# The sample-state inputs of a Mamba-2 layer made one slot sooner, in a two-layer decoder step on one Trainium2 core

### What does this kernel compute?

```python
wts = cb[..., None] * decay * dtc[:, None]
y = jnp.einsum('btsgr,bsgrp->btgrp', wts, xc)
y = y + jnp.einsum('btgn,bgrpn->btgrp', Cc, hs) * jnp.exp(acum)[..., None]
to_end = jnp.exp(acum[:, -1:] - acum) * dtc
hs = jnp.exp(acum[:, -1])[..., None, None] * hs + jnp.einsum('bsgr,bsgrp,bsgn->bgrpn', to_end, xc, Bc)
```

### Which lines change?

GpSimd gets a step `b_first`, called at the head of each slot. It makes `b_xw` for pair k in slots 1, 2, 4, 6 instead of 1, 3, 5, 7, ahead of the slot's copies and fill, as soon as the pair before has been used up (`b_yst`); in slots 1, 3, 5, 7 it also issues the next load of `b_sT` there, ahead of copies and fill. ScalarE's two copies of `b_xw` into `b_x3` and VectorE's subtraction move with it: for pairs 1 to 3 they stand in the even slot before, ScalarE's behind the copy of the prompt's state and ahead of the square, VectorE's behind the state adds. For pair 0 they stay where they were. In the last group TensorE's mix 0 goes ahead of the first output chunk.

```diff
             for j in range(10):
+                if j == 0:
+                    b_mix(Count(7), 1, 0)
                 if j < C_PART:
                     out_chunk(Count(C_BIN + 96 + j), N_BIN, j, Count(ED_BIN + 2 * KT + 2 * j), *b_out, range(4, 12),
                               b_glo if j == 0 else None, range(21, 29))
-                b_mix(Count(7), 1, j)
+                if j > 0:
+                    b_mix(Count(7), 1, j)
...
+            def samples_high(n):
+                wait(act, b_xwr, n.plus(1))
+                A(b_x3[0:TS, :], b_xw[0:TS, 2, :], ACT.Copy)
+                A(b_x3[TS:2 * TS, :], b_xw[0:TS, 2, :], ACT.Copy).then_inc(b_xhigh, 1)
...
                     A(b_dec[:], b_dec[:], ACT.Exp, scale=-1.0).then_inc(b_dexp, 1)
-                    wait(act, b_xwr, u.times(4).plus(k + 1))
-                    A(b_x3[0:TS, :], b_xw[0:TS, 2, :], ACT.Copy)
-                    A(b_x3[TS:2 * TS, :], b_xw[0:TS, 2, :], ACT.Copy).then_inc(b_xhigh, 1)
+                    if k == 0:
+                        samples_high(n)
...
                     A(b_sp[:], ps[:, M3, 0:P], ACT.Copy).then_inc(b_spr, 1)
+                    if k < 3:
+                        samples_high(n.plus(1))
                     wait(act, b_yg, n.plus(1))
...
+            def samples_low(n):
+                wait(dve, b_xhigh, n.plus(1))
+                TT(b_x3[2 * TS:3 * TS, :], b_xw[0:TS, 2, :], b_x3[0:TS, :].bitcast(F32), ALU.subtract).then_inc(b_xlow, 1)
...
                     TT(b_dec[:], b_dec[:], b_cb[:].unsqueeze(1).to_broadcast([P, 2, SC]), ALU.mult).then_inc(b_wts, 1)
-                    wait(dve, b_xhigh, n.plus(1))
-                    TT(b_x3[2 * TS:3 * TS, :], b_xw[0:TS, 2, :], b_x3[0:TS, :].bitcast(F32), ALU.subtract).then_inc(b_xlow, 1)
+                    if j == 2:
+                        samples_low(n)
...
                         TT(s, s, ps[:, M0 + half, :].rearrange("p (b n) -> p b n", b=4), ALU.add).then_inc(b_sadd, 1)
+                    if k < 3:
+                        samples_low(n.plus(1))
...
+            def b_first(u, j):
+
+                if j in (1, 2, 4, 6):
+                    k = j // 2
+                    n, uv, ch = u.times(4).plus(k), u.value, slice(k * P, (k + 1) * P)
+                    until(b_xs_out, u.plus(1))
+                    until(b_yst, n.times(2))
+                    for b in range(3):
+                        w = P if b < 2 else TS
+                        m = G.tensor_tensor(b_xw[0:w, b, :].rearrange("p (h e) -> p h e", e=64),
+                                            b_xdt[0:w, b, ch].rearrange("p (h e) -> p h e", e=64),
+                                            b_end[0:w, uv, b, 2 * k:2 * k + 2].unsqueeze(2).to_broadcast([w, 2, 64]), ALU.mult)
+                    m.then_inc(b_xwr, 1)
+                if j in (1, 3, 5, 7):
+                    k = (j - 1) // 2
+                    n = u.times(4).plus(k)
+                    if not (u.base == B_GROUPS - 1 and k == 3):
+                        until(b_yraw, n.plus(1))
+                        load_state(n.plus(1))
...
                 for j in range(10):
+                    if mixed is not None:
+                        b_first(mixed, j)
                     b_post(u, p, j)
...
             for j in range(10):
+                b_first(Count(7), j - 1)
                 b_mix(Count(7), 1, j)
```

More of the change, by code:

```diff
@@ L1688, in b_post @@
                     pool.dma_start(o["bconv"][u.value], b_new[:]).then_inc(b_new_out, 16)
+            def b_first(u, j):
[16 more added lines that the diff above has]
+                        load_state(n.plus(1))
             def b_mix(u, p, j):
-                uv = u.value
                 def select(k):
@@ L1706, in b_mix @@
                     n = u.times(4).plus(k)
[L1707 to L1718, removed]
                     if k < 3:
```

### What did one profiled run look like?

One profiled execution on the slowest core, in us unless ns is written; L12 is line 12 of the kernel. 1 busy time (PEld: TensorE's weight loads), 2 busy tenths in 40 slices (PEclk: granted clock), 3 DMA queues, 4 the chain that ended last, 5 costly groups with the idle time before them and its releaser, 6 DMA issues.

```text
span 3309.7 us, 63483 instructions
## 1 busy us (share of the span) xinstructions
PE 3126.7 (94%) x23228; PEld 3056.7 (92%) x23228; DVE 2109.6 (64%) x3130; ACT 1337.5 (40%) x1741; POOL 908.0 (27%) x1139
## 2 busy tenths in 40 slices
PE   7999999999999999998888888988899999999997
PEld 7999999999999999988788887987799999999997
DVE  5655567676457775567775676676677774476744
ACT  5333335444334444443443343343354443344432
POOL 2110113322012331224541443343432320023221
PEclk9999999999999999999898999999899999999999
DMA  5455454444454444535444444444544445544444
GB/s 202 156 185 180 154 178 166 165 165 150 162 173 165 164 153 165 181 131 195 159 155 164 159 168 160 162 175 160 181 158 164 161 154 165 176 165 165 157 158 143
DMA packets 91404, 545.86 MB, mean 165 GB/s; under 512 B 11688, under 2 KB 12528, under 8 KB 43904
## 3 DMA queue, kind: packets, MB, share of 16 engines
q1 hardware_dynamic: 71872, 466.98, 41.7%
q0 software_dynamic: 19392, 76.98, 6.3%
HBM read 510.92 MB, written 32.99 MB: 164 GB/s over the span
## 4 chain that ended last, share of the span: by engine, by line
PE 74%; DVE 7%; issue 6%; ACT 4%; POOL 4%; DMA 3%; DVEq 0%; POOLq 0%; ACTq 0%; SPq 0%
PE ps L407 24%; PE ps L409 23%; PE ps L408 23%; PE ps L414 3%; ACT w_hi L702 2%; DMA b_s<-b_s_in 2%; POOL b_s L1726 1%; POOL b_xw L1715 1%; DVE b_u L1407 1%; DVE w_lo L1047 1%; DVE b_s L1478 1%; DVE b_u L1409 1%; DVE b_u L1405 1%; POOL b_new L1681 0%; DVE work L1489 0%
## 5 line engine op out<-in xcount | busy, mean ns | idle before, releaser
L407 PE MATMUL ps<-hn_hi,w_hi 128*128 128x288 f32 x4896 | 1475.8, 301 | 30.2 <-DVE w_lo L1047 16.8
L408 PE MATMUL ps<-hn_lo,w_hi 128*128 128x288 f32 x4896 | 1459.4, 298 | 0.0
L409 PE MATMUL ps<-hn_hi,w_lo 128*128 128x288 f32 x4896 | 1454.1, 297 | 0.0
L1047 DVE TENSOR_TENSOR w_lo<-w_raw,w_hi 128x2048 fp32r<-128x2048 f32 (+1 forms) x482 | 1027.8, 2132 | 567.9 <-ACT w_hi L702 567.9
L702 ACT ACTIVATE w_hi<-w_raw 128x2048 fp32r<-128x2048 f32 (+1 forms) x482 | 857.9, 1780 | 1056.9 <-PE ps L409 1047.0
L407 PEld LDWEIGHTS ps<-hn_hi,w_hi 128*128 128x128 f32 x4896 | 934.6, 191 | 41.5 <-issue 22.3
L409 PEld LDWEIGHTS ps<-hn_hi,w_lo 128*128 128x128 f32 x4896 | 936.4, 191 | 0.0
L408 PEld LDWEIGHTS ps<-hn_lo,w_hi 128*128 128x128 f32 x4896 | 935.3, 191 | 1.0
L1644 POOL COPY f_new<-f_pad 128x2 f32 x176 | 238.5, 1355 | 1074.0 <-ACT f_u L879 1074.0
L407 PE MATMUL ps<-act_hi,w_hi 128*128 128x288 f32 x1408 | 413.8, 294 | 5.0 <-DVE w_lo L1047 4.7
L408 PE MATMUL ps<-act_lo,w_hi 128*128 128x288 f32 x1408 | 415.4, 295 | 0.0
(11 more groups left out here) (286 smaller groups left out, 3247.8 us busy)
## 6 DMA issues: line engine op xcount, KB each, us to landing
w_raw<-wf_up_in SPq DMA_DIRECT2D x176, 1024.0 KB, 4.9
w_raw<-wf_down_in SPq DMA_DIRECT2D x128, 704.0 KB, 4.0
w_raw<-wb_in_in SPq DMA_DIRECT2D x80, 1024.0 KB, 4.9
w_raw<-wa_in_in SPq DMA_DIRECT2D x48, 1024.0 KB, 4.9
w_raw<-wb_out_in SPq DMA_DIRECT2D x32, 1024.0 KB, 4.9
w_raw<-wa_out_in SPq DMA_DIRECT2D x16, 1024.0 KB, 4.9
b_sT<-b_sT_in POOLq DMA_DIRECT2D x32, 512.0 KB, 5.1
b_s<-b_s_in POOLq DMA_DIRECT2D x32, 512.0 KB, 5.5
```

What stands on the lines that cost most here:

```text
L407: nc.tensor.matmul(out, w_hi[:, s, col], hi[:, t, :], start=first and k == 0, stop=False)
L408: nc.tensor.matmul(out, w_hi[:, s, col], lo[:, t, :], start=False, stop=False)
L409: m = nc.tensor.matmul(out, w_lo[:, s, col], hi[:, t, :], start=False, stop=end)
L1047: TT(w_lo[:, s, 0:cols], w_raw[:, s, 0:cols], w_hi[:, s, 0:cols].bitcast(F32), ALU.subtract).then_inc(w_low, 1)
```

### How long did it take before?

| | us |
|---|---|
| median of 3 runs (lowest to highest) | 3312.91 (3312.38 to 3314.21) |
| the profiled execution | 3311.35 |
| its span, first to last instruction | 3309.7 |
| TensorE busy | 3126.7 (94%) |
| VectorE busy | 2109.6 (64%) |
| ScalarE busy | 1337.5 (40%) |
| GpSimd busy | 908.0 (27%) |

### Did it help?

Run time went down by 1.5%.

The changed kernel takes 3262.15 us (median of 4 runs, 3260.42 to 3264.96) against 3313.56 us for the kernel before on the same chip (4 runs, 3312.38 to 3314.44): a ratio of 0.9845, 95% interval 0.9834 to 0.9857, or 51 us less. The forecast was 37 us less, 3276 us, with a range from 3254 to 3302. The profiled execution took 3262.68 us, span 3261.1: 48.7 us less than the one before.

The account below looks back on a forecast made before the run. The prediction took GpSimd's order, a loop through `b_xw`, `b_s`'s load and decay, as the bound. Pairs gain 0.7+1.0+2.9 = 4.6 us per stretch, 32 over seven, plus 5 in the tail: 37 us, 3276 us, range 3254 to 3302.

Parts of the forecast that it names:

- Load at W+1.45: GpSimd, ordinary pair: `b_s` load issued 1.45 us after W, the end of VectorE's weights; some 0.8 us sooner.
- rival B: GpSimd shut out through all three VectorE taps: load at W+2.45, gain 19 us, 3294 us; chance 0.2.
- D: Slower: new `b_x3` wait ahead of the taps, load later than W+2.8; 16 us slower, 3329 us; chance 0.07.
- Decay of 1.9 us: GpSimd's decay of `b_s`, no longer meeting `w_lo`, runs W+7.3 to W+9.2, lasting 1.9 us instead of 3.0.
- third pair: Two more DMA issues before the load, at W+2.5; state adds end W+10.7 instead of W+14.8; 2.9 us, mean group.
- The landing: `b_s` load, issue to data there: kept at 5.8 us, so a sooner issue lands equally sooner.
- second pairs: State adds done at W+10.8, the following subtraction at W+11.7 where the adds ended at W+12.76: 1.0 us gained.
- nobody waits: `b_sT` load, issued before GpSimd's copies, a slot ahead of its use: claimed to keep no engine waiting.
- first pair: First pair of each group: subtraction stays behind the weights, 0.3 us more before the taps; gain 0.7 us.
- a side branch: TensorE's 40.4 us wait for `b_x3`, taken as beside GpSimd's loop, so the price was worked out on the loop.
- The new wait: Even slot, VectorE's subtraction behind the state adds waits for `b_xw` and ScalarE's copies: about 0.6 us, counted in full.
- The tail: Behind the last group: mix 0 moved ahead 2.1 us, last decay wait gone 3 us; 5 us, between 3 and 5.5.

Follow-up runs that it names:

- Run 3: Kernel before, sample rows copied from `b_xdt` instead of `b_xw`, so ScalarE and VectorE no longer wait for the products (samples' state update unweighted): 3281.24 us.
- run 1: Changed kernel with only the load of `b_sT` put back at its old place, directly ahead of the load of `b_s`: 3291.85 us.
- run 4: Changed kernel with the load of `b_sT` and the sample copies and subtraction at their old places, products still sooner: 3285.44 us.
- run 7: Changed kernel with the sample copies and their subtraction back at their old place behind the weights, GpSimd's order as changed: 3254.82 us.
- run 5: Changed kernel with the load of `b_sT` back directly ahead of `b_s`'s, but bringing only one eighth (64 KB for 512 KB): 3272.06 us.
- run 8: Changed kernel with the load of `b_sT` ahead of the first pair's products instead of behind them: 3259.87 us.
- run 11: Kernel before with only TensorE's order in the tail changed, mix 0 ahead of the first output chunk: 3309.57 us.
- run 2: Kernel before with only the load of `b_sT` moved to the head of the slot before; products and copies stay: 3299.33 us.

### Why was the prediction right, and where its size was off?

The direction, the place and the range held. Step by step, by its own parts:

**Load and decay.** Load at W+1.45: 1.36 in the followed pair, 1.37 in the mean, so rival B (W+2.45) and D (later than W+2.8) fell. That the figure agrees is luck in part: read from the earlier trace rows, GpSimd's first copy was to end at W+0.05, right behind the weights; it ended at W+0.52, behind the first tap, and the steps from there to the load took 0.84 us for the 1.4 forecast. Decay of 1.9 us, clear of `w_lo`: 2.0, with the last quarter of a microsecond of `w_lo` beside it. Run 3 shows by itself what it is worth that the two do not meet. The rivals' own sums run from the load to the end of the subtraction in 10.0 us where the forecast's takes 10.2; with 10.2, B ends at W+12.65 and D's turning point is W+2.6, which changes no verdict.

In the third pair the load left at W+2.30 for W+2.5.

**The landing was the mis-sized term.** The sum let the load leave 0.8 us sooner and kept 5.8 us from issue to landing (the followed pair's; the mean of seven is 5.39). It measured 4.6 in the followed pair and 4.80 in the mean. That 1.0 us times seven second pairs is 7 of the 9 us by which the stretches beat the forecast, if the adds follow one for one: they came at W+9.73 for the forecast W+10.8. The step that failed is the one from "the load issued then, some 0.8 sooner" to a landing 0.8 sooner, with `b_sT`, for which "nobody waits", counted only as half a microsecond of GpSimd's queue. The runs show the reverse in these pairs. The sooner issue gives next to nothing (runs 1 and 4, the changed kernel and run 7, compared under run 5). What gives is that `b_s` no longer stands behind 512 KB of `b_sT`: it is there at W+6.17 in the mean where it was at W+7.62, 1.45 us sooner for the 0.8 forecast. Had `b_sT` stayed, the landing would have been 6.3 to 6.8 us (runs 1 and 4).

**By pair.** From period to period in the mean of seven groups, the first pair gained 20.69-20.31 = 0.4 (forecast 0.7), the second 21.50-19.17 = 2.3 (1.0), the third 19.77-16.61 = 3.2 (2.9). Together 5.9 for 4.6, times seven 41 for 32. (The forecast's third pair runs on to the window's end, this one to W3.) The first pair's shortfall has the same cause: there `b_sT` is still issued not long before `b_s`, behind the products, the landing is 6.16 us, and run 8 brings it to 5.12 and the pair's gain to 0.9.

**One loop or two.** The prediction followed one loop through GpSimd and called the wait for `b_x3` a side branch. Run 3 refutes that: without that wait, and with GpSimd's order untouched, the time falls by 32 us. The two chains were within about a microsecond of each other, and the sum came out near because the change shortens both; it priced one of them, and that it came so near is luck in part.

**The new wait** of 0.6 us in the even slot is there, 0.47 us, 15.9 us in all with the first pairs'. The prediction took it as the price of the move; run 7 shows that no such price was needed.

**The tail.** 5 forecast, 7.2 measured. Mix 0's move gives 3.2 for 2.1 (run 11), by the traces; why it gives more than the time of mix 0 itself stays open. The end gives the other 4 for 3: the wait of 4.85 for the last decay is gone as forecast, and the wait for the last tiles fell by 6.05-2.15 = 3.9.

**TensorE.** Its own work was taken as 54.47 us a stretch at the least; it fell to 51.26. The stretch of some 59 us came out at 58.0.

### What carries over to other kernels?

When a wait is removed, look for the chain that ends just behind it, and remove a little of both before pricing either: here one part alone was worth 13 us, the other 28, both 56 (the last two with the tail's 3). A DMA issue that nobody waits for is not free to place: count the bytes that go ahead of the transfer that somebody waits for, and look whether a sooner issue is a sooner landing. After a change that helps, undo its parts one by one; one of them here cost 8 us.

### What did the runs show of the hardware?

The landing of one and the same 512 KB load ran from 3.8 us to 6.8 us in the mean of seven groups, by what was under way when it left: issued at W+1.7, 2.4 us behind the 1 MB weight load, it took 3.8 us with `b_sT` issued nearly 8 us ahead (run 2), 4.7 with 64 KB issued 0.9 us ahead (run 5) and 6.3 with 512 KB issued 0.9 us ahead (run 1); issued at W+1.2 with the 512 KB ahead it took 6.8 (run 4). The data rate was 410 to 437 GB/s in its densest slices. Issued sooner, it took as much longer: 5.6 us from W+0.7, 4.8 from W+1.4 (run 7, the changed kernel), with nothing moved for GpSimd's queue until about W+3.2, when 0.91 to 0.98 MB of SyncE's weight load were through.

Whether GpSimd's copy gets in at the end of VectorE's weights went with what VectorE has next: with a subtraction of 32 rows, which starts 0.04 us after the weights' end, the copy ended 0.06 us after them (run 7); with a tap of 128 rows, which starts 0.07 us before it, 0.52 us after, at the end of that tap (the changed kernel). In the earlier trace rows it got in ahead of such a tap, behind `w_lo`; which of rows, gap and what went before decides, no run separates. The Trainium skill (SBUF — State Buffer, Who interferes with whom) says that a VectorE instruction with two inputs from SBUF and a GpSimd instruction that reads SBUF block each other; the 1.50 us of the SiLU product beside the decay agree with it, and the order at a boundary stays open.
